# A post-norm convolutional decoder layer: which layer-normed tiles TensorE transposes in the first down phase, and when

**Trace summary.** The page is one execution under the profiler, slowest core; times in us unless marked ns, Lnnn a source line. Parts: engine busy times, 40 slices in busy tenths (PEclk is TensorE's granted clock), DMA queues, the critical chain, the costliest instruction groups (busy, mean ns, idle before and its releaser), DMA issues.

```text
span 1204.2 us, 20136 instructions; the slowest of 8 cores (1196.5 to 1204.2 us)
## 1 busy us (share of the span) xinstructions
PE 1176.2 (98%) x7128; PEld 638.2 (53%) x7128; DVE 616.0 (51%) x932; ACT 235.7 (20%) x437; POOL 190.8 (16%) x302
## 2 busy tenths in 40 slices
PE   8999999989999999999799999999999999999997
PEld 4544444445555666654355555545444466666443
DVE  2223228756555565718886556564736532222366
ACT  3211100011222235310011222235320011111000
POOL 0111102301101023312111100123212110000111
PEclk9999999999999999999899999999999999999999
DMA  8799987977666569894457666569963254443033
GB/s 278 116 200 149 150 145 175 192 185 125 112 109 109 130 133 177 182 210 135 136 145 125 114 107 113 132 139 172 196 164 121 91 106 84 72 71 88 21 110 105
DMA packets 78290, 163.26 MB, mean 136 GB/s; under 512 B 9136, under 2 KB 35952, under 8 KB 76896
## 3 DMA queue, kind: packets, MB, share of 16 engines
q0 software_dynamic: 28352, 76.07, 40.3%
q1 hardware_dynamic: 49840, 85.91, 24.2%
HBM read 206.41 MB, written 32.37 MB: 198 GB/s over the span
## 4 chain that ended last, share of the span: by engine, by line
PE 92%; DVE 3%; DMA 2%; issue 1%; POOL 1%; SPq 1%; ACT 0%; DVEq 0%; ACTq 0%; POOLq 0%
PE ps L577 50%; PE ps L641 22%; PE ps L738 11%; PE ps L1021 5%; PE ps L856 1%; DMA sb_RW<-xta 1%; PE ps L659 1%; DMA xscr<-sb_tq 1%; PE ps L434 1%; PE ps L990 1%; PE ps L962 1%; DVE sb_stt L478 1%; DVE sb_xb L503 1%; DVE sb_xr L474 0%; POOL sb_mv L482 0%
## 5 line engine op out<-in xcount | busy, mean ns | idle before, releaser
L577 PE MATMUL ps<-sb_xB,sb_ring 128*128 128x352 bf16 (+1 forms) x2112 | 319.6, 310 | 0.0
L577 PE MATMUL ps<-sb_xA,sb_ring 128*128 128x512 bf16 (+1 forms) x1472 | 311.6, 370 | 2.3 <-DVE sb_ring L1197 1.9
L584 DVE TENSOR_TENSOR sb_hT<-sb_sg,ps 128x352 bf16<-128x352 f32 (+3 forms) x224 | 129.6, 579 | 344.4 <-PE ps L577 321.6
L641 PE MATMUL ps<-sb_RW,sb_hT 128*128 128x512 bf16 x1364 | 297.5, 381 | 0.0
L577 PEld LDWEIGHTS ps<-sb_xB,sb_ring 128*128 128x128 bf16 x2112 | 205.9, 98 | 106.9 <-issue 1.1
L582 ACT ACTIVATE sb_sg<-ps 128x352 f32<-128x352 f32 (+3 forms) x224 | 113.8, 508 | 597.6 <-PE ps L577 479.4
L577 PEld LDWEIGHTS ps<-sb_xA,sb_ring 128*128 128x128 bf16 x1472 | 142.9, 98 | 157.4 <-issue 4.7
L641 PEld LDWEIGHTS ps<-sb_RW,sb_hT 128*128 128x128 bf16 x1364 | 133.5, 98 | 161.6 <-issue 2.9
L372 POOL DMA_DIRECT2D sb_ring<-wgu x84 | 46.7, 555 | 462.3 <-PE ps L577 400.2
L474 DVE SCALAR_TENSOR_TENSOR sb_xr<-sb_xr,ps 128x1024 f32<-128x1024 f32 x47 | 57.2, 1217 | 86.2 <-PE ps L641 78.1
L482 POOL TENSOR_SCALAR sb_mv<-sb_mv 128x1 f32<-128x1 f32 (+1 forms) x50 | 43.5, 870 | 363.1 <-DVE sb_mv L480 355.8
(11 more groups left out here) (102 smaller groups left out, 609.3 us busy)
## 6 DMA issues: line engine op xcount, KB each, us to landing
sb_ring<-wgu POOLq DMA_DIRECT2D x84, 512.0 KB, 6.9
sb_RW<-wd POOLq DMA_DIRECT2D x33, 512.0 KB, 10.8
sb_wring<-win POOLq DMA_DIRECT2D x40, 256.0 KB, 5.3
sb_RW<-uscr SPq DMA_DIRECT2D x128, 67.0 KB, 5.1
sb_xr<-xp SPq DMA_DIRECT2D x16, 512.0 KB, 7.8
x1s<-sb_xr SPq DMA_DIRECT2D x16, 512.0 KB, 3.8
sb_xr<-x1s SPq DMA_DIRECT2D x16, 512.0 KB, 9.7
x2s<-sb_xr SPq DMA_DIRECT2D x16, 512.0 KB, 6.9
```

Of the source, the lines that this page charges most:

```text
L577: ins = e.matmul(bank(bk, n), lhsT=ring[:, s, c:c + 128], rhs=xcol(k, tok0, n), start=(k == 0), stop=(k == KC - 1))
L584: P.op("dve", lambda e: e.tensor_tensor(out=hT[:, f, l0:l0 + n], in0=sg[:, q, :n], in1=bank(bu, n), op=ALU.mult), reads=[("sg", q)] + pst( ...
L641: ins = e.matmul(ps[:n, (yb + h) * 512:(yb + h + 1) * 512], lhsT=hT[:, f, l0:l0 + n], rhs=wd[:, f, h * 512:(h + 1) * 512], start=(f == 0), ...
```

**Timings so far.**

| | before |
|---|---|
| median of 3 executions | 1208.29 us (1206.06 to 1209.5) |
| the profiled execution | 1206.11 us |
| its span, slowest core (core 2) | 1204.2 us |
| spans of cores 0 to 7 | 1196.9, 1199.6, 1204.2, 1199.0, 1202.4, 1199.0, 1198.9, 1196.5 us |
| granted TensorE clock, cores | 0.993 to 0.996 of full |
| busy: TensorE, VectorE, ScalarE, GpSimd | 1176.2, 616.0, 235.7, 190.8 us |
| chain of waits: TensorE's share | 92% |

**Reference program.**

```python
def swiglu(x, w_gate, w_up, w_down):
    return (jax.nn.silu(x @ w_gate) * (x @ w_up)) @ w_down
...
def trunk_layer(x, ctx_a, ctx_b, ln_f1_g, ln_f1_b, f1_wg, f1_wu, f1_wd,
...
    x = layer_norm(ALPHA * x + 0.5 * swiglu(x, f1_wg, f1_wu, f1_wd), ln_f1_g, ln_f1_b)
    m, new_a, new_b = token_mixers(x, ctx_a, ctx_b, w_in, b_in, w_dw_a, b_dw_a,
                                   ln_conv_g, ln_conv_b, w_dw_b, w_o, b_o)
    x = layer_norm(ALPHA * x + m, ln_mix_g, ln_mix_b)
    x = layer_norm(ALPHA * x + 0.5 * swiglu(x, f2_wg, f2_wu, f2_wd), ln_f2_g, ln_f2_b)
```

**Patch.** In the first down phases, a tile that waits for TensorE's transpose carries the place (`i`) at which it was put down, and it is transposed only once the matmuls of place `i + 2` or later are issued. In block 0 the last two tiles (6 and 7), where it was the last alone, go through TensorE, both in the mixer's slot for it; tile 6 no longer goes through `xscr`. In block 1 the last tile alone still does; the sample tile, put down at place 4, is transposed behind the matmuls of place 6, where it was behind those of place 5. The matmuls, the layer norms and the outputs are the same.

```diff
--- before.py
+++ after.py
@@ -679,8 +679,8 @@
                 else:
                     mms(i, 0, NFC, h_outer=(final and b == 1 and i == len(tl) - 1))
                 land_moves()
-                while pend:
-                    xpose(*pend.pop(0), tb())
+                while pend and pend[0][2] <= i - 2:
+                    xpose(*pend.pop(0)[:2], tb())
                 for h in aux.get(i, ()):
                     h()
                 if final and b == 1 and i == len(tl) - 1:
@@ -694,10 +694,10 @@
                     if not final:
                         c = ln_tail2(ctx)
                         store_xr(t, slots[i], spill(0, t), [("x1", t)])
-                        if t < 16 and i < len(tl) - 1:
+                        if t < 16 and i < len(tl) - (2 if b == 0 else 1):
                             xmove(t, c)
                             return []
-                        return [(t, c)]
+                        return [(t, c, i)]
                     ln_tail(ctx)
                     if final:
                         store_xr(t, slots[i], prow(yp, t) if t < 16 else ys[:, :])
@@ -711,7 +711,7 @@
                     return pend, lambda: pend.extend(fin_tail(i, ctx))
                 pend.extend(fin(i))
                 if late is not None:
-                    pend.extend(fin(*late))
+                    pend.extend((t_, c_, i) for (t_, c_, _) in fin(*late))
                     late = None
                 pre(i + nsk)
 
@@ -1088,7 +1088,7 @@
             cs = block_C(b)
             cb5.items, cb5.i = ([6, 7, 4, 5] if b == 0 else [4, 5, 6, 7]), 0
             side.append((cs[0], gC))
-            side.append((lambda: [xpose(*p, cb5()) for p in pend], 1.0))
+            side.append((lambda: [xpose(*p[:2], cb5()) for p in pend], 1.0))
             for i, th in enumerate(cs[1:]):
                 side.append((th, gC))
             if b == 1:
```

**Predicted.** TensorE was taken to bound the kernel, on 92% of the chain of waits. Gains of 6.7 us (block 0) and 3.7 us (block 1) sum to 10.4, counted as 10: from 1208.3 to 1198.3 us, range 1194 to 1203.5.

**Effect.** Faster: a run takes 0.82% less time than it did.

The changed kernel takes 1197.89 us (median of 4, 1196.44 to 1198.09) against 1207.17 us before in the same session (median of 4, 1205.92 to 1209.5). The ratio is 0.9918 with a 95% interval of 0.9899 to 0.9938: faster by 0.6 to 1.0%. In the later session of the experiments some executions took 1240 us and more, with the cores of one die or of both at a granted clock of 0.84 to 0.98, and every median and difference given for that session is of the other executions.

The account below looks back on a forecast made before the run.

Parts of the forecast that it names:

- the DRAM round trip of tile 6: Block 0, core 2: the 5.78 us wait and 1.5 us of slow matmuls go, eight more transposes cost 0.6 us; gain 6.7 us.
- a maximum over cores: Block 0: core 2 gains 6.7 us; core 7, without the wait, loses 0.6 us, its span 7.7 us shorter; cores end close.
- the sample tile's wait: Block 1: of TensorE's 8.7 us wait for the sample tile's normed rows, 2.6 + 1.1 = 3.7 us return on every core.
- The main reason: Block 1: VectorE works through its tiles without a pause, so only its idling until the mixer, 2.6 us, can close up.
- Without a pause: Block 1: where TensorE waits for the sample tile, VectorE works through its tiles with no pause there.
- One step of it: Block 1, mixer: TensorE waits for banks 0 and 1, freed by VectorE 1.1 us before use; this adds 1.1 us gain.
- the 2.6 us of idling: Block 1: VectorE's idle times of 1.68, 0.45 and 0.46 us until the mixer, which can be closed up.
- the case that the time would rise: Both blocks: three shorter waits, lower-clock matmuls and new mixer waits erase the gain, add some 4 us: 1212 us; slower 0.03.
- the likely case: Whole kernel: 10 us gained, from 1208.3 to 1198.3 us, with no large TensorE wait left to take it back; faster 0.88.
- another core might become the slowest: Whole kernel: the slowest core's sum is 10.4 us, but 10 is counted because another core may then be slowest.

**Why the prediction was right.**

The change was forecast at 1198.3 us, with 0.88 for faster, and measured 1197.89 us against 1207.17 before. The main cause is two single waits of TensorE, the engine that bounds the kernel. The wait for tile 6's round trip through DRAM (up to 5.8 us, on some cores) is gone, and of the wait of 8.7 us for the sample tile's rows, which all cores had, some 4 us came back. With each part run alone, the first gave 0.59% and the second 0.41%; together they gave 0.96%.

**Block 0: the DRAM round trip of tile 6, forecast 6.7 us on the slowest core.** This held. On core 2 the stretch around the wait became 7.0 us shorter, and in the session of the experiments the kernel with only the sample tile's part took 6.2 us more than the whole change. The gain consists of the wait (5.8 us) and of the matmuls behind it, 3.62 us instead of 5.10, less the transposes' extra half a microsecond (1.06 instead of 0.61 us). The forecast read the metric rightly as a maximum over cores. With this part alone the fastest core stayed where it was (1196.7 to 1197.6 us over the executions, 1196.1 to 1197.4 before), yet the kernel gained 7.2 us, because the slowest core came down: the distance between them was 8.7 to 11.9 us before and is 2.8 to 4.0 us with this part. How long a core waits for the transfer changes from run to run: core 2 waited 5.8 us in both profiled executions that have it, but the next longest wait was 4.1 us on core 4 in one and 3.7 us on core 7 in the other. The kernel pays for the unluckiest core. A rest of the wait can still appear, for tile 5: 1.7 us on one core with this part alone, and 1.4 us on one core of the changed kernel with less work for VectorE.

**Block 1: the sample tile's wait, forecast to return 3.7 of 8.7 us.** The size held: with block 0's part alone the kernel took 4.2 us more than the whole change, and on core 2 the time from the sample tile's first layer norm operation (575.70 us before, 569.89 after) to the projection of the last four tiles (627.07 and 617.38) fell by 9.69 - 5.81 = 3.9 us. The main reason held as well: VectorE needs 8.9 to 9.0 us for each tile and goes from one to the next without waiting for TensorE, so removing TensorE's wait could only close VectorE's own idling for TensorE, 1.68, 0.45 and 0.46 us. "Without a pause", as the forecast had it, is not exact: inside each tile but the last VectorE waits 0.9 us for GpSimd, before the change and after, so GpSimd's step belongs to the chain. TensorE ran ahead and then waited twice for VectorE, 1.4 and 3.6 us. With four VectorE passes of about 1.28 us left out of the layer norms (the residual then lacks its scale and bias), these waits fell to 0.2 us and nothing on core 2, and the kernel gained a further 6.7 us. That shows VectorE's chain as the cap.

**One step of it was wrong, and a second error hid it.** The forecast said that TensorE would also wait for PSUM banks 0 and 1, which VectorE had freed 1.1 us before they were used, and added these 1.1 us of slack to the 2.6 us of idling. No such wait came. The next up item (the gate and up matmuls for one group of tokens) has sixteen matmuls: the first eight write bank 0, whose reader is ScalarE, and only the eight behind them write bank 1, which VectorE reads. After the change TensorE starts at 612.83 us, while VectorE frees bank 1 at 613.19 + 0.68 = 613.87 us. The binding slack was that of the last tile's rows: before, VectorE had written them at 619.27 + 1.28 = 620.55 us and TensorE began to transpose them at 623.17, 2.6 us later. By the trace of before that allows 2.6 + 2.6 = 5.2 us, and at the start of these transposes (623.17 us before, 612.03 after) 11.14 - 5.81 = 5.3 us were there. The missing term was the clock. It was named only for the case that the time would rise, yet it came in the likely case too: after the wait of 3.6 us the transposes and the next 16 matmuls ran slower (4.71 us instead of 3.62 for the 16), which took about 1.4 us back and left 3.9. An error of 1.5 us in the slack and one of 1.4 us in the clock cancelled; that the sum came out better than its terms is luck.

**What was left over.** Of the 3.7 + 6.7 = 10.4 us, 10 were counted, as another core might become the slowest. In the profiled execution it did (core 4 instead of core 2), and core 2 itself gained 9.3 us of span. The measured fall of the median was 9.3 us, and 0.96%, or 11.6 us, in the second session, where the kernel before was slower.

**What to carry to other kernels.**

When the bounding engine waits for a result, look at whether the engine that makes it has idle time of its own until the next place where the two meet. Moving the wait returns only that idle time plus the smallest slack behind it, and the rest reappears as waits further on; work taken from the producer returned more (here 6.7 us for 5.1 us of work). For a kernel timed by its slowest core, compare one wait over all cores: a transfer wait that is 5.8 us on one core and absent on another costs close to its largest value, and a fixed cost of half a microsecond on each core that removes it is well spent. In counting the slack of a buffer pair, take each buffer with its own reader and its own first use.

**What the runs showed of the hardware.**

The granted clock of TensorE fell behind some of its waits and not behind others, and that decided what a wait cost. The windows of core 2 after the change (length, PE, PEld, DVE, ACT and POOL busy time and count, granted clock, DMA share, GB/s):

```profile
577.60:578.90 1.30, 0.00 (x0) 0.00 (x0) 1.20 (x3) 0.27 (x1) 0.00 (x0) 1.00 0.27 41
578.93:583.00 4.07, 4.01 (x18) 1.86 (x20) 2.96 (x5) 0.00 (x0) 1.88 (x2) 1.00 0.53 169
608.50:612.00 3.50, 0.00 (x0) 0.00 (x1) 3.18 (x4) 0.00 (x0) 0.54 (x1) 0.95 0.60 119
612.83:617.40 4.57, 4.57 (x19) 1.88 (x18) 4.46 (x7) 1.62 (x2) 0.00 (x0) 0.76 0.80 199
```

Behind the idle 1.4 us the granted clock stayed at 1.00. Behind the idle 3.6 us it was 0.76 over the next 4.57 us, a mixture of the two levels of 1.2 and 2.4 GHz: the weight loads of the first matmuls there start 0.43 us apart (rows below). At the full clock 16 matmuls take 3.62 us and 32 take 7.07, so one more takes 0.216 us. The Trainium skill, "TensorE: Matmul & The Clock Gate", section "Wait — 56ns, not 53.3ns?", has 426.7 ns at the lower and 215.7 ns at the higher level for this width; the traces agree with both.

```profile
613.26 0.15 PEld L577 LDWEIGHTS ps<-sb_xA,sb_ring 128*128 128x128 bf16 x1 [0.28 <-issue]
613.69 0.15 PEld L577 LDWEIGHTS ps<-sb_xA,sb_ring 128*128 128x128 bf16 x1 [0.28 <-issue]
```

The price varied from core to core. Behind the wait of 3.6 us the same 16 matmuls took 4.71 to 6.18 us on seven cores of the changed kernel, which is 1.1 to 2.6 us lost. In the trace of the same kernel in the second session core 6 waited 3.57 us and lost nothing: its 16 matmuls took 3.62 us at a granted clock of 1.00. That variation was not expected, and what sets it within one kernel is open.

The eighth core of the first trace, core 6, shows that the place of the loss matters too. There the clock fell already behind the first, shorter wait, of 1.68 us:

```profile
577.43 20.84 PE L641 MATMUL ps<-sb_RW,sb_hT 128*128 128x512 bf16 x88 [1.68 <-DVE sb_xr L474]
```

The granted clock was 0.69 from 577.43 to 583.00 us, and the 88 matmuls took 20.84 us where the other cores took 19.15. TensorE so came to the last tile's rows 1.7 us later, waited 1.9 us for them instead of 3.6, and its next 16 matmuls took 3.62 us. Time that TensorE loses while VectorE sets the pace costs nothing; core 6 had the shortest span of the eight, 1192.1 us. In the trace of the second session core 5 went the same way (20.84 us, a second wait of 1.89 us, and the shortest span, 1192.7 us).
